# Delta inverse as T(I-BT): the subtraction moves from after the second product to between the two products

## What was changed

`Y` becomes I - BT, formed by VectorE from PSUM with the identity (the operation takes the place of ScalarE's copy). The two products of a level are then T(I - BT), the new inverse, and its transpose, complete in PSUM. ScalarE copies both to `TJ` in one instruction of 128x512, and at level 5 copies them to `W` and `TF`. VectorE has no operation behind the second product any more. Each engine's order of the other work stays. The semaphores `tt` (now ScalarE's copies) and `ye` (now VectorE's results) change sides, and the waits follow.

```diff
@@ -47,8 +47,8 @@
 COL_ROWS = 2304
 COL_XD = 2320
 LEVELS = 6
-TT_TILE = LEVELS + 2
-YE_TILE = LEVELS
+TT_TILE = LEVELS + 1
+YE_TILE = LEVELS + 1
 CELL = 64
 QUADS = tuple((h, g) for h in range(4) for g in range(2))
 NORMS = (C_QA, C_QA + 1, C_KA, C_KC, C_KC + 1, C_QC, C_QC + 1)
@@ -566,7 +566,7 @@
                         if lv < 2 and i:
                             pool.wait_ge(e["y"].sem, e["y"].at(l, LEVELS * (i - 1) + (5 if lv else 4)))
                         if lv == 2:
-                            pool.wait_ge(e["tt"].sem, e["tt"].at(l, TT_TILE * i + 2))
+                            pool.wait_ge(e["ye"].sem, e["ye"].at(l, YE_TILE * i + 2))
                         if lv >= 3:
                             pool.wait_ge(e["y"].sem, e["y"].at(l, LEVELS * i + lv - 2))
                         pool.tensor_tensor(b["B0" if lv % 2 == 0 else "B1"], b["LT"][i % 2],
@@ -930,7 +930,7 @@
                         pe.wait_ge(dv[0]["lt"].sem, dv[0]["lt"].at(l, i + 1))
                     elif i:
                         for o in range(2):
-                            pe.wait_ge(dv[o]["tt"].sem, dv[o]["tt"].at(l, TT_TILE * (i - 1) + 2))
+                            pe.wait_ge(dv[o]["ye"].sem, dv[o]["ye"].at(l, YE_TILE * (i - 1) + 2))
                     for h in range(4):
                         r, c = 4 * d + h, h // 2
                         sel = tb[64:72, T_BC + 128 * (2 * d + c):T_BC + 128 * (2 * d + c) + 128]
@@ -966,14 +966,17 @@
                         for d in range(2):
                             b, e = dd[d], dv[d]
                             pe.wait_ge(e["bm"].sem, e["bm"].at(l, LEVELS * i + lv + 1))
-                            pe.wait_ge(e["tt"].sem, e["tt"].at(l, TT_TILE * i + (lv + 1 if lv > 1 else 1)))
+                            if lv == 1:
+                                pe.wait_ge(e["ye"].sem, e["ye"].at(l, YE_TILE * i + 1))
+                            else:
+                                pe.wait_ge(e["tt"].sem, e["tt"].at(l, TT_TILE * i + lv - 1))
                             in_cells(inverse_cells(d, 0), b["B0" if lv % 2 == 0 else "B1"],
                                      lambda r, h: b["TJ"][r, 0, h, :]).then_inc(e["y"].sem, 1)
                         for d in range(2):
                             b, e = dd[d], dv[d]
-                            pe.wait_ge(e["ye"].sem, e["ye"].at(l, YE_TILE * i + lv))
-                            if lv == 1:
-                                pe.wait_ge(e["tt"].sem, e["tt"].at(l, TT_TILE * i + 2))
+                            pe.wait_ge(e["ye"].sem, e["ye"].at(l, YE_TILE * i + 2 + lv))
+                            if lv == 1 and i:
+                                pe.wait_ge(e["tt"].sem, e["tt"].at(l, TT_TILE * i - 1))
                             y, j = (lambda r, h: b["Y"][r, h, :]), (lambda r, h: b["TJ"][r, 1, h, :])
                             in_four(inverse_cells(d, 1), (j, y), inverse_cells(d, 2), (y, j)).then_inc(e["p1"].sem, 1)
                         if i + 1 < NT and lv < 5:
@@ -984,7 +987,7 @@
                 def cross(i):
 
                     for d in range(2):
-                        pe.wait_ge(dv[d]["tt"].sem, dv[d]["tt"].at(l, TT_TILE * i + TT_TILE - 1))
+                        pe.wait_ge(dv[d]["tt"].sem, dv[d]["tt"].at(l, TT_TILE * i + TT_TILE - 2))
                         if i:
                             pe.wait_ge(dv[d]["ose"].sem, dv[d]["ose"].at(l, i))
                     for h in range(4):
@@ -997,7 +1000,6 @@
                 def corner(i):
                     for d in range(2):
                         pe.wait_ge(dv[d]["tt"].sem, dv[d]["tt"].at(l, TT_TILE * i + TT_TILE))
-                        pe.wait_ge(dv[d]["ye"].sem, dv[d]["ye"].at(l, YE_TILE * i + LEVELS))
                     for h in range(4):
                         for d in range(2):
                             mm = fp32(bank(out_bank(d), CELL, CELL * h)[half(d), :],
@@ -1349,8 +1351,17 @@
                     for lv in range(1, LEVELS):
                         for d in range(2):
                             b, e = dd[d], dv[d]
-                            act.wait_ge(e["y"].sem, e["y"].at(l, LEVELS * i + lv))
-                            act.copy(b["Y"], inverse_cells(d, 0)).then_inc(e["ye"].sem, 1)
+                            act.wait_ge(e["p1"].sem, e["p1"].at(l, (LEVELS - 1) * i + lv))
+                            if lv < LEVELS - 1:
+                                act.copy(b["TJ"].rearrange("p j h t -> p (j h t)"), bank(inverse_bank(d), 512, 256)).then_inc(e["tt"].sem, 1)
+                            else:
+                                act.copy(b["W"][half(d)], inverse_cells(d, 1)[half(d)]).then_inc(e["tt"].sem, 1)
+                        if lv == LEVELS - 1:
+                            for d in range(2):
+                                for g in range(2):
+                                    r, o = half(g), half(1 - g)
+                                    w = act.copy(dd[d]["TF"][r, :, r], inverse_cells(d, 2)[o])
+                                w.then_inc(dv[d]["tt"].sem, 1)
                         if i + 1 < NT and lv in (2, 4):
                             decay(i + 1, lv // 4)
                         if i and lv < 4:
@@ -1362,7 +1373,7 @@
                     for d in range(2):
                         b, e = dd[d], dv[d]
                         act.wait_ge(e["y"].sem, e["y"].at(l, LEVELS * i + LEVELS))
-                        act.copy(b["W"][half(1 - d)], hc(bank(out_bank(d), 256, 256)[half(1 - d), :])).then_inc(e["ye"].sem, 1)
+                        act.copy(b["W"][half(1 - d)], hc(bank(out_bank(d), 256, 256)[half(1 - d), :])).then_inc(e["tt"].sem, 1)
 
                 def corner(i):
                     for d in range(2):
@@ -1763,7 +1774,7 @@
                         b, e = dd[d], dv[d]
                         ve.wait_ge(dv[1]["b1"].sem, dv[1]["b1"].at(l, i + 1))
                         for j in range(2):
-                            ve.tensor_tensor(b["TJ"][:, j], id4, start_cells(d, j), ALU.subtract).then_inc(e["tt"].sem, 1)
+                            ve.tensor_tensor(b["TJ"][:, j], id4, start_cells(d, j), ALU.subtract).then_inc(e["ye"].sem, 1)
 
                 def scaled_keys(i):
                     for d in range(2):
@@ -1779,17 +1790,8 @@
                     for lv in range(1, LEVELS):
                         for d in range(2):
                             b, e = dd[d], dv[d]
-                            z = inverse_bank(d)
-                            ve.wait_ge(e["p1"].sem, e["p1"].at(l, (LEVELS - 1) * i + lv))
-                            if lv < LEVELS - 1:
-                                tj = b["TJ"].rearrange("p j h t -> p (j h t)")
-                                ve.tensor_tensor(tj, tj, bank(z, 512, 256), ALU.subtract).then_inc(e["tt"].sem, 1)
-                            else:
-                                ve.tensor_tensor(b["W"][half(d)], b["TJ"][half(d), 0], inverse_cells(d, 1)[half(d)], ALU.subtract).then_inc(e["tt"].sem, 1)
-                                for g in range(2):
-                                    r, o = half(g), half(1 - g)
-                                    w = ve.tensor_tensor(b["TF"][r, :, r], b["TJ"][o, 1], inverse_cells(d, 2)[o], ALU.subtract)
-                                w.then_inc(e["tt"].sem, 1)
+                            ve.wait_ge(e["y"].sem, e["y"].at(l, LEVELS * i + lv))
+                            ve.tensor_tensor(b["Y"], id4, inverse_cells(d, 0), ALU.subtract).then_inc(e["ye"].sem, 1)
                         if i + 1 < NT and lv < 5:
                             (staging if lv % 2 else products)(i + 1, lv // 3)
                         if i and lv == 4:
```

## The computation

```python
lmat = jnp.where(strict, jnp.einsum('bhncd,bhnjd->bhncj', kb, k) * decay, 0.0)
eye = jnp.eye(C, dtype=jnp.float32)
t_inv = lax.linalg.triangular_solve(eye + lmat, jnp.broadcast_to(eye, lmat.shape),
                                    left_side=True, lower=True, unit_diagonal=True)
u = t_inv @ vb
w = t_inv @ (kb * jnp.exp(gc)[..., None])
...
v_new = u_c - w_c @ S
o_c = qg_c @ S + aqk_c @ v_new
S = S * gl[..., None, None] + jnp.swapaxes(kdec_c, -1, -2) @ v_new
```

## Baseline

| what | value |
|---|---|
| time, median of 3 runs | 3120.08 us |
| the profiled execution's own time | 3116.2 us |
| its span | 3114.4 us |
| TensorE busy over the span | 94% |
| VectorE busy over the span | 46% |
| ScalarE busy over the span | 28% |
| `Y` copied by ScalarE (L1353, 128x256), 100 times | 372 ns each |
| `TJ` updated by VectorE (L1786, 128x512), 80 times | 681 ns each |
| `W` by VectorE (L1788, 64x256), 20 times | 419 ns each |
| `TF` by VectorE (L1791, 64x256), 40 times | 419 ns each |
| `E` by ScalarE (L1346, 128x512, in SBUF) | 633 ns each |
| start of `TJ` by VectorE (L1766, 128x256), 40 times | about 415 ns each |

### One profiled run, no edit

One profiled execution on the slowest core, in us unless ns is written; L12 is line 12 of the kernel. 1 busy time (PEld: TensorE's weight loads), 2 busy tenths in 40 slices (PEclk: granted clock), 3 DMA queues, 4 the chain that ended last, 5 costly groups with the idle time before them and its releaser, 6 DMA issues.

```text
span 3114.4 us, 59146 instructions
## 1 busy us (share of the span) xinstructions
PE 2917.8 (94%) x25227; PEld 2735.9 (88%) x25227; DVE 1434.6 (46%) x2384; ACT 803.6 (26%) x1167; POOL 247.9 (8%) x297
## 2 busy tenths in 40 slices
PE   4999999898888989999998999998988988999999
PEld 3999999897577889999998999998955878999999
DVE  3434344613676444343355444445156765444444
ACT  2311221323432322212123121213234223212222
POOL 3000000100032100000010000001001311000001
PEclk6999999999899899999999999999989999999999
DMA  7253532122000133543421222121210002211221
GB/s 256 95 180 122 169 108 81 41 69 78 4 7 3 59 122 126 180 151 132 162 68 55 81 81 67 54 91 58 67 56 3 5 16 69 81 65 56 81 81 48
DMA packets 164010, 259.05 MB, mean 83 GB/s; under 512 B 12892, under 2 KB 131908, under 8 KB 163488
## 3 DMA queue, kind: packets, MB, share of 16 engines
q1 hardware_dynamic: 142112, 174.83, 17.4%
q0 software_dynamic: 21760, 82.20, 7.7%
HBM read 253.85 MB, written 3.15 MB: 83 GB/s over the span
## 4 chain that ended last, share of the span: by engine, by line
PE 65%; issue 25%; DVE 4%; ACT 3%; DMA 1%; POOLq 1%; DVEq 1%; POOL 0%; ACTq 0%
PE ps L601 49%; PE ps L588 12%; PE ps L624 2%; POOLq L485 1%; DMA PT<-mod_w 1%; ACT pexp L1315 1%; ACT pTs L1324 1%; PE ps L848 0%; DVE dTF L1791 0%; DVE dTJ L1766 0%; DVE PT L1434 0%; DVEq L1435 0%; DVE dkbg L1773 0%; DVE dvb L1773 0%; DVE dkdec L1773 0%
## 5 line engine op out<-in xcount | busy, mean ns | idle before, releaser
L601 PE MATMUL ps<-hh,uh 128*128 128x320 f32 x3744 | 863.8, 312 | 58.7 <-DVE hl L1461 48.6
L601 PE MATMUL ps<-hl,uh 128*128 128x320 f32 x3744 | 857.5, 310 | 0.0
L601 PE MATMUL ps<-hh,ul 128*128 128x320 f32 x3744 | 857.1, 310 | 0.0
L601 PEld LDWEIGHTS ps<-hh,uh 128*128 128x128 f32 x3744 | 628.9, 189 | 80.1 <-issue 68.7
L601 PEld LDWEIGHTS ps<-hl,uh 128*128 128x128 f32 x3744 | 630.8, 189 | 0.0
L601 PEld LDWEIGHTS ps<-hh,ul 128*128 128x128 f32 x3744 | 629.9, 189 | 0.0
L1426 DVE TENSOR_TENSOR ul<-raw,uh 128x1024 fp32r<-128x1024 f32 x322 | 390.8, 1234 | 346.7 <-ACT uh L1122 330.8
L1471 DVE SCALAR_TENSOR_TENSOR xT<-ps,modT,xT 128x128 f32<-128x128 f32 x736 | 371.3, 547 | 290.7 <-PE ps L601 288.7
L1122 ACT CAST uh<-raw 128x1024 fp32r<-128x1024 f32 x322 | 323.7, 1046 | 508.0 <-PE ps L601 375.2
L1492 DVE SCALAR_TENSOR_TENSOR PT<-ps,PT 128x640 f32<-128x640 f32 x88 | 72.5, 824 | 680.7 <-PE ps L601 680.7
L601 PE MATMUL ps<-gh,uh 128*128 (+1 forms) x1408 | 322.9, 310 | 4.4 <-DVE xT L1471 4.4
(11 more groups left out here) (244 smaller groups left out, 2293.2 us busy)
## 6 DMA issues: line engine op xcount, KB each, us to landing
raw<-ffn_w SPq DMA_DIRECT2D x264, 512.0 KB
PT<-mod_w POOLq DMA_DIRECT2D x72, 1024.0 KB, 9.1
raw<-w_in SPq DMA_DIRECT2D x40, 512.0 KB
raw<-w_out SPq DMA_DIRECT2D x8, 768.0 KB
ub<-mixer_tables POOLq DMA_DIRECT2D x2, 2176.0 KB, 8.8
out<-PT SPq DMA_DIRECT2D x5, 512.0 KB, 3.3
PT<-x_sample SPq DMA_DIRECT2D x4, 512.0 KB, 6.4
raw<-w_out SPq DMA_DIRECT2D x16, 128.0 KB
```

Source lines behind the costliest of these rows:

```text
L601: last = pe.matmul(pair(q)[:, lo:hi], wt[:, wk * P:(wk + 1) * P], mv(mk, lo, hi), start=start and i == 0 and p_ == 0, stop=stop and i == n ...
```

## A guess before measuring

VectorE was taken to hold the path at a tile's end, TensorE to work nearly without a break elsewhere. Losses of 16 and 14 us less 10 us gave +20 us, cut to +16: 3136 us, between 3108 and 3156 us.

## Measured

Slower: a run takes 1.4% more time than it did.

The changed kernel takes 3162.07 us (median of 4 runs, 3161.72 to 3164.18) against 3120.01 us before (3118.82 to 3121.53): the ratio is 1.0135, with a 95% interval of 1.0113 to 1.0156. It is slower by 42 us. The span of its profiled execution is 3160.5 us (3114.4 us before).

What follows compares the result with a forecast made beforehand.

Steps and rivals of the forecast that it cites:

- the likelier side: Whole kernel: slower by over 0.2%, chance 0.65; within 0.2% 0.13; faster by over 0.2% 0.22.
- the queue behind VectorE's other work: VectorE's order: `Y` now stands behind VectorE's other work, and TensorE's second product waits for it.
- The latency of a level: Each level: hardly changes, 0.37 + 0.68 us becomes about 0.42 + 0.63 us.
- The loss at a tile's start: Level 1: `Y` comes behind `scaled_keys`, second product, broadcasts and `corner` follow it; 2 us in each of 8 tile starts, 16 us.
- Stalls within the levels: Levels with `staging`: about 1 us new stall in one level of most tiles and four of a first tile, 14 us.
- The shorter end of a tile: Tile end, without VectorE's `W` and `TF` differences: gives back about 1 us in each of 10, 10 us.
- cut from 20 to 16 us: Sum of the terms: +20 us, cut to +16 us since some stalls will overlap with waits already there.
- the tile's end is what counts: Tile ends: VectorE's 2.5 us leave the path at 8, TensorE finds other work in waits; about 3100 us, faster's chance 0.22.

## Afterwards

### Why the prediction was right in its direction and wrong in its size

The forecast was 3136 us, between 3108 and 3156 us, and slower as the likelier side. The kernel took 3162.07 us, so the side and the queue behind VectorE's other work were right and the size was off by more than a factor of two (16 us forecast, 42 us measured).

The main cause: `Y`, on which TensorE's second product waits, moved from ScalarE, which was idle when it was needed, to VectorE, whose program has other work ahead of it. At a tile's start this is `scaled_keys` (six multiplications by VectorE, of a tile's keys and values): TensorE stood still for 3.58 us, where before it did the second product, the broadcasts and `corner`. With `scaled_keys` put behind `Y` of level 1 and nothing else altered the kernel took 1.0023 times the time before instead of 1.0135. With VectorE copying `Y` in the kernel before, and nothing else altered, it took 1.0179 times.

The step that failed: the forecast added up waits and let TensorE run behind them as fast as before; a lower clock was put at nothing. Behind the wait of 3.58 us, 9 us ran at a mean granted clock of 0.62, and the 16 broadcasts took 2.08 instead of 1.16 us. With that wait filled by products that nobody reads, so that `Y` came no sooner but the clock stayed at 1.00, the tile that had gone from 28.93 to 33.92 us took 31.77 us. The clock is thus 2.1 of its 5.0 us. It also stands in the first tile of a layer: there the kernel with `scaled_keys` moved has the same program as the changed kernel, and in the second layer it took 22.56 us at a clock of 1.00, the changed kernel 25.14 us at 0.86, the kernel before 19.26 us; 2.6 of 5.9 us are the clock.

At full clock the forecast's terms come out near what was measured. Take a tile from the start of its inverse (`first_inverse`) to the next one's:

- The latency of a level was said to stay about the same. Right: 372 + 681 ns became 418 + 586 ns. With `Y` back on ScalarE and ScalarE's copies of the new inverse kept (the subtraction left out), the kernel took 0.9968 times the time before.
- The loss at a tile's start was put at 2 us in 8 tiles, 16 us. The first product of level 2 began 5.87 us into the tile before the change, 8.20 us with the wait filled, 9.68 us in the changed kernel: 2.3 us from the order, 1.5 us more at the lower clock.
- Stalls within the levels were put at 1 us in each of four levels of a layer's first tile and 1 us in most other tiles. In the first tile TensorE stopped for `Y` in four levels, 1.14 to 1.33 us each. In the second tile it was not level 2 that stalled but level 5, by 1.02 us, where `Y` stands behind `products` and `state_step`; from level 2's first product to level 5's second one it took 21.41 us with the wait filled, against 19.57 us before, 1.8 us more.
- The shorter end of a tile was to give back 1 us in each of 10. Right: from level 5's second product to the next `first_inverse` 3.49 us became 2.17 us, as `W` and `TF` are off VectorE.
- Together this is 2.8 us for a tile with one on either side (6 of them; 2 us in the forecast: 2 at the start, 1 within, 1 back at the end) and 3.3 us for a first tile (2 of them; 3 us in the forecast: 4 within, 1 back). By an estimate from these rows the order alone costs 23 us where the forecast had 18 us. The lower clock adds some 18 us (6 times 2.1 and 2 times 2.6), less about 4 us that the kernel before lost by it in three of its own tiles (30.2 instead of 29 us). The last tile of each layer is not in this sum.
- The sum was then cut from 20 to 16 us because stalls were expected to overlap with waits already there. The runs do not bear this out: TensorE was busy 26.89 of 28.93 us in a tile before, which left 2 us of waits to hide them in.
- The chance that the tile's end is what counts and the kernel comes out at 3100 us was put at 0.22. Freeing VectorE is indeed worth something: with `Y` on ScalarE and VectorE out of the levels a tile took 27.3 to 28.2 us. The change spent that gain, and more, by putting `Y` on the engine it had freed.

Left open: why the clock fell in some tiles with short stops and not in others, and how much of the difference stands in the last tile of each layer. With `scaled_keys` moved, the remaining 0.23% is about the 7.8 us that the two first tiles still lose, where `Y` stands behind `staging` and `products`. With `Y` on ScalarE and VectorE out of the levels they took 19.75 and 18.66 us, 0.5 us less in all than before the change; no run took that place in the order away alone.

### What to carry to other kernels

Before moving an operation to another engine, look at what that engine's program has ahead of it at that point, not at its busy share: VectorE was 46% busy, and still TensorE waited 3.6 us for `Y` at the start of a tile, because VectorE's program had six operations of `scaled_keys` ahead of it. What TensorE waits for belongs on the engine that is idle at that moment, or ahead of work that nobody waits for yet, as `scaled_keys` is. And a new wait of TensorE should be priced with the clock behind it: here a stop of 3.6 us per tile cost another 2.1 us in slower products. Filling the stop with work that serves nothing, and looking at the clock, tells the two prices apart.

### What the runs showed of the hardware

The granted clock of TensorE fell to the lower of its two levels (1.2 of 2.4 GHz) behind the stop of 3.58 us in an otherwise busy stretch: mean 0.62 in the 9 us at and behind its end, 1.00 again in the next 9 us. The Trainium skill, "TensorE: Matmul & The Clock Gate", section "Part 1: The HAM clock gate", names these two levels and says that the gate is set by how busy the engine has been recently; the trace agrees, and products without use in the stop kept it at 1.00. How long one stop is does not decide it alone. In the kernel before, a stop of 1.10 us (at 960.50 us) was followed by the lower level (mean 0.52 from 961.0 to 964.5 us). With `scaled_keys` moved, a stop of 1.75 us was followed by it once (at 907.01 us; 0.57 from 908 to 912 us) and once not (at 967.85 us; 1.00 from 967.5 to 972 us).

VectorE's operations on two SBUF operands took about twice as long while GpSimd worked. VectorE's timeline of the kernel before, in `scaled_keys`:

```profile
898.43 0.95 DVE L1773 TENSOR_TENSOR dvb<-PT,gsm 128x256 f32<-128x256 f32 x1
899.31 0.94 DVE L1773 TENSOR_TENSOR dkdec<-PT,gsm 128x256 f32<-128x256 f32 x1
900.17 0.95 DVE L1773 TENSOR_TENSOR dkbg<-PT,gsm 128x256 f32<-128x256 f32 x1
901.04 0.41 DVE L1773 TENSOR_TENSOR dvb<-PT,gsm 128x256 f32<-128x256 f32 x1
```

and GpSimd's masks of the same time, which end at 900.83 us:

```profile
897.49 3.34 POOL L572 TENSOR_TENSOR dB<-dLTb,tb 128x256 f32<-128x256 f32 x4 [1.60 <-DVE dTJ L1766]
```

The Trainium skill, "SBUF — State Buffer", section "Who interferes with whom", has the two engines share a port pair that only one can hold at a time; the 0.95 against 0.41 us fit that. The first operation of each `scaled_keys` is an exception, with 0.51 us beside GpSimd's first mask. With `scaled_keys` put later the slow ones moved along: GpSimd's masks ended at 903.30 us, the operations begun at 901.79 and 902.64 us took 0.93 and 0.95 us, the four from 903.51 us on 0.41 us. By this reading a part of the 3.7 us that stood ahead of `Y` was GpSimd's doing; no run took GpSimd's work away. `Y` by VectorE, with one operand in PSUM, shows nothing of it (402 to 423 ns over all 100, of which 60 ran beside GpSimd for over 0.2 us).
